# Decoder trunk on eight cores: first loads gated by the constants, three norms' sums and the pooled rows moved to VectorE

## The chip, the cores and the metric

The kernel runs as one program on the 8 cores of one Trainium2 chip. Each core takes one prompt of 2048 tokens and 16 of the 128 sample tokens. The time of a run is that of its slowest core, in device microseconds.

## What is computed

One layer of a decoder, for a prompt group and a sample group with the same weights:

```python
h = rmsnorm(x, g_mix); u = h @ w_in
a, val, gate = u[..., :512], u[..., 512:1024], u[..., 1024:]
glu = val * sigmoid(gate)
# group A: for channel group g with window w in (2, 4, 8, 16)
d = win_sum(a, w) / min(w, pos + 1) - a;  ya = (d @ w_map + b_map) * scale
# group B: causal depthwise convolution of width 31
y = conv(glu) + b_dw;  yb = silu(layernorm(y) * ln_g + ln_b)
x = x + concat(ya, yb) @ w_out
x = x + cross_attn(rmsnorm(x, g_attn), *mem_kv(mem, g_mem, w_k, w_v))
x = x + (silu(h2 @ w_gate) * (h2 @ w_up)) @ w_down      # h2 = rmsnorm(x, g_ffn)
y = rmsnorm(x, g_final)
```

The outputs are y for both groups, the states of pooling and convolution, and the memory's K and V.

## The kernel before

Each core's 16 + 2048 columns lie in five tiles (`TILES`): tiles 0 and 1 have 264 columns (tile 0's first 16 are the sample tokens), tiles 2 to 4 have 512. Pooling and convolution go by "quads" `q`: quad 0 is tiles 0 and 1, quads 1 to 3 are tiles 2 to 4. Every engine runs a program written out by hand, in order; semaphores join them, and one instruction that waits holds up all behind it on its engine. So the order of the calls at the end of each program is what sets the work around the change.

**Norm.** `squares` (L724) lets ScalarE square the 8 chunks of a tile into a buffer of two. The sum over chunks is made in one of three ways, chosen by `adder` (L143): "sums" gives each square to TensorE as an f32 matmul with ones (L355), "addv" adds them on VectorE and "addg" on GpSimd (`chunk_adds`, L1052), with one matmul behind (L359). `norm_rstd` takes Ln and Exp on ScalarE.

**Late tiles.** Tiles 0 to 2 are projected before their norm is known: `h_late` (L1088) only casts and multiplies by the gain; `gate` and `a_late` (L1096, L1116, L1122, VectorE) multiply the projection by 1/rms when they take it out of PSUM. Tiles 3 and 4 and the memory are normalised first by `h1` and `norm_rows` (L1076).

**Projection.** `w_in_pair(t, j)` (L391, L346) makes value and gate of channel group j in two PSUM banks, `w_in_a(t)` the four pooling groups. TensorE takes its 8 banks in turn, and `bank_for` waits for the instruction that empties the bank's last content. `glu` (L1164) multiplies value and sigmoid into G, `shifted` copies G to R by DMA, and `conv` (L426) is 128 narrow matmuls a quad.

**Pooling.** GpSimd's `windows(q)` makes for each channel group g the window sums by g + 1 adds (L1490) in the two buffers `pt`, then `pooled(q, g)`: a multiplication by 1/w (L1449; for the first 16 columns of quad 0 by a row of constants, L1447) and a subtraction of a (L1454) into H. `pool_map(q)` on TensorE takes them. `a_halo(q)` and the second add of group g wait for `pooled` of the group before.

**Other steps that are named later.** `sample_conv` (L1519 to L1531, GpSimd) is the convolution of the sample tokens; `ln_stats`, `ln_centre`, `ln_scale` (L1174 to L1196, VectorE) the layer norm; `out_adds` (L1203) the residual. Tile 4's x is loaded by SP late, since its place holds the sample states and tile 2's 1/rms; the load waits for `a_late(2)`.

## Time and profile before

| | us |
|---|---|
| median of 3 runs (lowest, highest) | 983.42 (982.29, 983.52) |
| the profiled execution, all cores | 985.22 |
| span of its slowest core, core 2 | 983.7 |
| spans of the other seven | 967.7 to 979.6 |

| engine | busy us | share of the span |
|---|---|---|
| TensorE, matmul | 873.7 | 89% |
| VectorE | 475.8 | 48% |
| ScalarE | 353.7 | 36% |
| GpSimd | 220.8 | 22% |

A timeline row gives the start, the length, engine, line, operation, destination and source, count, and in brackets the idle time of the engine before it and what ended it. All names of SBUF are `arena`, PSUM is `ps`. PE is TensorE, DVE VectorE, ACT ScalarE, POOL GpSimd. Lines are those of the kernel before.

### The profile page before, as it was taken

Reading aid. Unit: us, or ns where it says so; the run is one execution under the profiler, and the core shown is the slowest. Engines: PE = TensorE matmul, PEld = TensorE weight load, DVE = VectorE, ACT = ScalarE, POOL = GpSimd, SP = SyncE. Lnnn points to the kernel's source line nnn. Section 1 sums busy time; section 2 is a strip of 40 time slices with the busy share of each in tenths; the row PEclk is TensorE's granted clock in tenths of the full one; section 3 lists DMA queues with packets and bytes.
Section 4 is the critical chain, followed back from the end, with each engine's and each line's share of the span. In section 5 each row is a group of like instructions: output and inputs, shape, how many; then the busy total and the mean of one; then the engine's idle time right before and its main releaser. Section 6 shows DMA issues by size and latency. Waiting matters only on the chain.

```text
span 983.7 us, 15743 instructions; the slowest of 8 cores (967.7 to 983.7 us)
## 1 busy us (share of the span) xinstructions
PE 873.7 (89%) x5366; PEld 467.3 (48%) x5366; DVE 475.8 (48%) x882; ACT 353.7 (36%) x686; POOL 220.8 (22%) x258
## 2 busy tenths in 40 slices
PE   3767687799998799998989898999999999999984
PEld 2524335344555334444434357544485446744463
DVE  2456463815776564474546344233232334334755
ACT  2434565545645535545322222111111111113673
POOL 1060878462713234401100100100001000000240
PEclk9987889899999989999999999999999999999997
DMA  7991928056599733338626780530004400000223
GB/s 144 240 229 39 137 47 173 4 76 106 107 158 169 144 67 54 63 57 148 109 47 105 129 150 1 82 79 1 1 1 68 94 0 1 1 1 2 104 107 135
DMA packets 35613, 83.17 MB, mean 85 GB/s; under 512 B 3664, under 2 KB 20304, under 8 KB 34640
## 3 DMA queue, kind: packets, MB, share of 16 engines
q0 software_dynamic: 10368, 49.98, 29.6%
q1 hardware_dynamic: 25168, 32.20, 13.8%
q8 instruction: 45, 0.74, 0.3%
q14 instruction: 32, 0.26, 0.1%
HBM read 111.13 MB, written 12.12 MB: 125 GB/s over the span
## 4 chain that ended last, share of the span: by engine, by line
PE 69%; DMA 8%; ACT 7%; DVE 7%; issue 5%; POOL 2%; DVEq 0%; SPq 0%; ACTq 0%; POOLq 0%
PE ps L346 62%; DMA arena<-x 4%; PE ps L391 2%; DVE arena L1052 2%; POOL arena L1052 2%; DVE arena L1076 2%; DMA v_out<-arena 2%; PE ps L426 1%; DMA arena<-ck 1%; ACT arena L736 1%; PE ps L359 1%; ACT arena L859 1%; ACT L749 1%; DVE arena L1096 1%; DMA arena<-cv 1%
## 5 line engine op out<-in xcount | busy, mean ns | idle before, releaser
L346 PE MATMUL ps<-arena 128*128 128x512 bf16 (+3 forms) x4184 | 758.7, 342 | 35.3 <-DVE arena L1164 11.3
L346 PEld LDWEIGHTS ps<-arena 128*128 128x128 bf16 x4184 | 404.0, 100 | 380.4 <-issue 75.0
L1384 DVE TENSOR_TENSOR arena<-ps,arena 128x512 bf16<-128x512 f32 (+1 forms) x110 | 64.3, 587 | 214.6 <-PE ps L346 183.4
L990 ACT ACTIVATE arena<-ps 128x512 f32<-128x512 f32 (+1 forms) x110 | 56.0, 512 | 310.5 <-PE ps L346 310.0
L1219 DVE TENSOR_TENSOR arena<-arena,ps 128x512 f32<-128x512 f32 (+1 forms) x160 | 93.2, 584 | 65.1 <-PE ps L346 62.2
L736 ACT ACTIVATE arena<-arena 128x512 f32<-128x512 f32 (+2 forms) x152 | 80.6, 560 | 95.7 <-DVE arena L1052 47.0
L1052 DVE TENSOR_TENSOR arena<-arena 128x512 f32<-128x512 f32 (+1 forms) x87 | 60.4, 694 | 36.3 <-ACT arena L736 25.5
L1064 POOL TENSOR_TENSOR arena<-arena 128x512 f32<-128x512 f32 x16 | 20.3, 1309 | 188.0 <-ACT arena L752 188.0
L1547 POOL DMA_DIRECT2D arena<-w_ffn x22 | 11.7, 547 | 213.9 <-PE ps L346 205.2
L1052 POOL TENSOR_TENSOR arena<-arena 128x512 f32<-128x512 f32 (+1 forms) x35 | 42.1, 1204 | 75.1 <-ACT arena L736 61.8
L391 PE MATMUL ps<-arena 128*128 128x512 bf16 (+1 forms) x160 | 40.4, 389 | 17.7 <-DVE arena L1164 7.3
L1490 POOL TENSOR_TENSOR arena<-arena 128x526 f32<-128x526 f32 (+3 forms) x40 | 46.2, 1156 | 43.0 <-ACT arena L780 32.5
L1076 DVE SCALAR_TENSOR_TENSOR arena<-arena 128x512 bf16<-128x512 f32 (+2 forms) x64 | 44.5, 757 | 8.9 <-ACT arena L752 8.9
L859 ACT ACTIVATE arena<-ps,arena 128x256 bf16<-128x256 f32 x64 | 35.2, 560 | 30.1 <-DVE arena L1250 26.1
L1239 DVE TENSOR_REDUCE arena<-ps 128x2 f32<-128x512 f32 x32 | 21.7, 687 | 36.8 <-PE ps L346 36.7
L391 PEld LDWEIGHTS ps<-arena 128*128 128x128 bf16 x160 | 16.8, 107 | 38.8 <-issue 32.2
L1203 DVE TENSOR_TENSOR arena<-arena,ps 128x512 f32<-128x512 f32 (+1 forms) x40 | 22.0, 580 | 18.0 <-PE ps L346 17.7
L355 PE MATMUL ps<-arena 128*128 128x264 f32 x32 | 13.0, 549 | 19.0 <-ACT arena L736 18.9
L1212 DVE TENSOR_TENSOR arena<-arena,ps 128x512 f32<-128x512 f32 x32 | 21.5, 686 | 16.5 <-PE ps L346 16.4
L749 ACT ACT_TABLE_LOAD x11 | 14.1, 1283 | 40.4 <-PE ps L359 40.4
L426 PE MATMUL ps<-arena 128*32 128x512 bf16 x512 | 28.6, 379 | 0.0
L1449 POOL TENSOR_SCALAR arena<-arena 128x512 f32<-128x512 f32 (+1 forms) x16 | 25.1, 1571 | 2.7 <-POOL arena L1490 1.8
(129 smaller groups left out, 528.5 us busy)
## 6 DMA issues: line engine op xcount, KB each, us to landing
arena<-w_ffn POOLq DMA_DIRECT2D x22, 768.0 KB, 13.1
arena<-arena SPq DMA_DIRECT2D x32, 270.0 KB, 11.7
arena<-ck POOLq DMA_DIRECT2D x16, 512.0 KB, 6.7
arena<-cv POOLq DMA_DIRECT2D x16, 512.0 KB, 6.4
y<-arena SPq DMA_DIRECT2D x6, 1024.0 KB, 4.5
arena<-x SPq DMA_DIRECT2D x4, 1024.0 KB, 12.9
arena<-w_in POOLq DMA_DIRECT2D x6, 512.0 KB, 9.7
arena<-x SPq DMA_DIRECT2D x2, 1056.0 KB, 14.0
```

Of the source, the lines that this page charges most:

```text
L346: ins = e.matmul(out=out, lhsT=l, rhs=r, start=(i == 0), stop=(i == n - 1))
L391: i = e.matmul(out=bank(b)[:, 0:n], lhsT=w_in[:, 2 * j, k, :], rhs=rhs[k], start=(k == 0), stop=(k == 7))
L426: i = e.matmul(out=bank(b)[32 * h:32 * h + 32, :], lhsT=diag[:, 4 * c + h, k, :], rhs=R[:, c // 2, h, c % 2, 4 * k:4 * k + 512], start=(k ...
L736: e.activation(out=sq[:, k % 2, 0:n], in_=src[:, k, c0:c0 + n], func=AF.Square).then_inc(*S.up("sq", *key, k))
L859: e.activation(out=pr[p_slot(n)][:, h * 256:(h + 1) * 256], in_=bank(B_("ex", n, h // 2 * 2 + 1))[:, (h % 2) * 256:(h % 2) * 256 + 256], f ...
L990: e.activation(out=fsg[:, i_step % 2, 0:n], in_=bank(B_("silu", bk, t, j))[:, 0:n], func=AF.Silu).then_inc(*S.up("silu", bk, t, j))
L1052: e.tensor_tensor(out=t[:, 0:n], in0=sq[:, 0, 0:n] if k == 1 else t[:, 0:n], in1=sq[:, k % 2, 0:n], op=ALU.add).then_inc(*S.up(name, *key, k))
L1076: e.scalar_tensor_tensor(out=dst(k), in0=src[:, k, c0:c0 + n], scalar=col(gain + k), in1=acc[acc_of(key)][:, 0:n], op0=ALU.mult, op1=ALU.m ...
L1219: e.tensor_tensor(out=x, in0=x, in1=bank(B_("xf", bk, t, d))[:, 0:n], op=ALU.add).then_inc(*S.up("xf", bk, t, d))
L1384: e.tensor_tensor(out=inter[i_tile % 2][:, j, 0:n], in0=bank(B_("inter", bk, t, j))[:, 0:n], in1=fsg[:, i_step % 2, 0:n], op=ALU.mult).the ...
L1449: e.tensor_scalar(out=src[:, o:527], in0=src[:, o:527], scalar1=1.0 / w, scalar2=None, op0=ALU.mult).then_inc(*S.up("mean", q, g))
L1490: e.tensor_tensor(out=dst[:, lo:527], in0=src[:, lo:527], in1=src[:, lo - sh:527 - sh], op=ALU.add).then_inc(*(S.up("win", q, g) if last e ...
```

## The change

- **First loads.** Tile 1's x and the second part of w_in are issued once VectorE has made `diag` from the constants, not once tile 0's x has landed. The later parts of w_in and tile 2's x wait for other parts than before; the sample state for the convolution waits for the fifth part, not for tile 2's x. ScalarE does one square of a single constant first.
- **Sums.** `adder` gives tile 1 and the memory to VectorE, which has tiles 2 and 3 (and 4) already. TensorE's eight f32 matmuls of tile 1 become one.
- **Order.** On TensorE `w_in_a(0)` and `w_in_a(1)` come ahead of tile 2's pairs, tile 2's norm sum after two of its pairs, tile 3's norm sum in the middle of the convolution, and the memory's sum after tile 3's first pair. On VectorE `a_late(0)` and `a_late(1)` come ahead of tile 2's gates, and tile 2's cast is split about `a_late(1)`.
- **Pooled rows.** The division by w and the subtraction become one instruction on VectorE, `pooled`, placed between other steps. GpSimd keeps the window adds and, for quad 0, the multiplication of the first 16 columns, whose constants are now w / min(w, t + 1). Quad 0's windows and the sample convolution alternate on GpSimd.

```diff
 def adder(key):
-    if key in (("n1", 0), ("n1", 1)):
+    if key == ("n1", 0):
         return "sums"
-    return "addg" if key in (("mem", 0), ("n3", 2)) or key[0] == "n2" and key[1] else "addv"
+    return "addg" if key == ("n3", 2) or key[0] == "n2" and key[1] else "addv"
...
             e.wait_ge(*S.at("con"))
+            e.activation(out=sq[:, 0, 0:1], in_=con[:, C_EPS:C_EPS + 1], func=AF.Square).then_inc(*S.up("table"))
+            e.wait_ge(*S.at("table"))
             squares(("n1", 0), 0, 8, [("x0",)])
             norm_rstd(("n1", 0))
-            squares(("n1", 1), 0, 8, [("x1",)])
+            squares(("n1", 1), 0, 4, [("x1",)])
             sigmoid(0, 0)
+            squares(("n1", 1), 4, 8, [])
+            sigmoid(0, 1)
             norm_rstd(("n1", 1))
...
+            sigmoid(3, 0)
             conv_sample()
             ln_squares(0)
             ln_squares(1)
-            sigmoid(3, 0)
...
+            def pooled(q, gs=range(4)):
+                h0 = 16 if q == 0 else hcol(QT[q][0])
+                for g in gs:
+                    if g == 0:
+                        e.wait_ge(*S.at("a_ps", QT[q][-1], 3))
+                    e.wait_ge(*(S.at("head", g) if q == 0 else S.at("win", q, g)))
+                    e.scalar_tensor_tensor(out=H[:, g, h0:h0 + 512], in0=pt[:, WIN_AT[g], 15:527], scalar=1.0 / POOL_W[g],
+                                           in1=a[:, g, 15:527], op0=ALU.mult, op1=ALU.subtract).then_inc(
+                        *S.up("pooled", q, g))
...
-            a_late(0)
-            a_late(1)
             h1(3)
+            chunk_adds(e, S, ("mem", 0), 1, 8)
             norm_rows(("mem", 0), C_GMEM, lambda k: mnt[:, k // 2, k % 2, :], src=mem)
...
             a_late(2)
+            pooled(1)
             out_adds(0, range(4))
...
             glu(4, 0)
+            pooled(2, (0,))
             glu(4, 1)
+            pooled(2, (1,))
...
+            pooled(3, (0,))
             chunk_adds(e, S, ("n2", 0), 1, 8)
-            out_adds(3, range(8))
+            pooled(3, (1,))
+            out_adds(3, range(4))
+            pooled(3, (2,))
+            out_adds(3, range(4, 8))
+            pooled(3, (3,))
...
-            e.wait_ge(*S.at("x0"))
+            e.wait_ge(*S.at("diag"))
             load_w_in(1)
             e.wait_ge(*S.at("w_in0"))
             load_w_in(2)
             e.wait_ge(*S.at("w_in1"))
             load_w_in(3)
+            e.wait_ge(*S.at("w_in2"))
+            load_w_in(4)
             e.wait_ge(*S.at("w_in3"))
-            load_w_in(4)
             load_w_in(5)
-            sample_conv()
-            adds(("mem", 0), 1, 8)
+            for i in range(4):
+                windows(0, (i,))
+                sample_conv((i,))
...
             load_x(0)
-            e.wait_ge(*S.at("x0"))
+            e.wait_ge(*S.at("diag"))
             load_x(1)
-            e.wait_ge(*S.at("w_in1"))
+            e.wait_ge(*S.at("w_in2"))
             load_x_halves(2)
-            e.wait_ge(*S.at("x2b"))
+            e.wait_ge(*S.at("w_in4"))
             e.dma_start(out=sc[:, :, 0:30, :], in_=sc_d).then_inc(*S.dma("sc"))
```

VectorE from tile 2's cast to tile 2's last gate, before (L1088 is `h_late`, L1052 a chunk add, L1096 a gate or the scaling in `glu`, L1158 and L1164 `glu`):

```order
L1088 TENSOR_SCALAR arena<-arena 128x512 [waits x2b]
L1088 TENSOR_SCALAR arena<-arena 128x512 x3
L1052 TENSOR_TENSOR arena<-arena 128x512 [waits sq]
L1052 TENSOR_TENSOR arena<-arena 128x512 [waits addv,sq] x6
L1096 TENSOR_TENSOR arena<-ps,arena 128x512 [waits g_ps,norm_rstd,glu]
L1096 TENSOR_TENSOR arena<-ps,arena 128x512 [waits g_ps,glu]
L1096 TENSOR_TENSOR arena<-arena 128x512 [waits v_ps,sig]
L1158 COPY arena<-arena 128x30 [waits gated,rc0]
L1164 TENSOR_TENSOR arena<-ps,arena 128x512 [waits g_halo]
```

The same place now (L1099 is `h_late`, L1133 `a_late`, L1063 a chunk add, L1185 `pooled`, L1107 a gate or the scaling):

```order
L1133 TENSOR_TENSOR arena<-ps,arena 128x264 [waits a_ps] x4
L1099 TENSOR_SCALAR arena<-arena 128x512 [waits x2b]
L1099 TENSOR_SCALAR arena<-arena 128x512 x3
L1063 TENSOR_TENSOR arena<-arena 128x512 [waits sum,sq]
L1063 TENSOR_TENSOR arena<-arena 128x512 [waits addv,sq] x6
L1185 SCALAR_TENSOR_TENSOR arena<-arena 128x512 [waits a_ps,pool_mean]
L1107 TENSOR_TENSOR arena<-ps,arena 128x512 [waits g_ps,norm_rstd,glu]
L1107 TENSOR_TENSOR arena<-ps,arena 128x512 [waits g_ps,glu]
L1185 SCALAR_TENSOR_TENSOR arena<-arena 128x512 [waits pool_mean]
L1107 TENSOR_TENSOR arena<-arena 128x512 [waits v_ps,sig]
```

`a_late(1)` has moved ahead, and two `pooled` that wait for GpSimd (`pool_mean`) stand before the first GLU of tile 2.

GpSimd from quad 0's third group on, now (L1520 is a window add, L1527 the first 16 columns, L1553 to L1565 the sample convolution); before, each group's window adds stood behind all four sample convolutions and the memory adds:

```order
L1520 TENSOR_TENSOR arena<-arena 128x526 [waits a_dv,win]
L1520 TENSOR_TENSOR arena<-arena 128x524 [waits win_part,pooled]
L1520 TENSOR_TENSOR arena<-arena 128x520 [waits win_part]
L1527 TENSOR_TENSOR arena<-arena 128x16 [waits win]
L1553 TENSOR_TENSOR arena<-arena 128x496 [waits sc,glu_s,sample_sums]
L1561 TENSOR_TENSOR arena<-arena 128x240 [waits sample_sums]
L1561 TENSOR_TENSOR arena<-arena 128x128 [waits sample_sums]
L1561 TENSOR_TENSOR arena<-arena 128x64 [waits sample_sums]
L1561 TENSOR_TENSOR arena<-arena 128x32 [waits sample_sums]
L1561 TENSOR_TENSOR arena<-arena 128x16 [waits sample_sums]
L1565 TENSOR_SCALAR arena<-arena 128x16 [waits sample_sums]
```

The scaling and the subtraction are gone from this engine, and the second add of each group waits for an instruction of VectorE (`pooled`).

VectorE after `a_late(2)`, now (L1107 is `a_late(2)`, L1225 `out_adds`); before, the output adds stood right behind `a_late(2)`:

```order
L1107 TENSOR_TENSOR arena<-ps,arena 128x512 [waits a_ps,a_halo]
L1107 TENSOR_TENSOR arena<-ps,arena 128x512 [waits a_ps] x3
L1185 SCALAR_TENSOR_TENSOR arena<-arena 128x512 [waits a_ps,win]
L1185 SCALAR_TENSOR_TENSOR arena<-arena 128x512 [waits win] x3
L1225 TENSOR_TENSOR arena<-arena,ps 128x264 [waits o_ps] x4
```

Quad 1's four pooled rows, each behind a window sum of GpSimd, now stand between the two.

## Rows read from the trace of the kernel before

**Rows 1.** Windows, core 2: PE, PEld, DVE, ACT, POOL busy; TensorE clock, DMA share, GB/s.
```profile
0.00:200.00 200.00, 139.12 (x860) 74.91 (x861) 106.02 (x188) 93.13 (x164) 94.37 (x123) 0.88 0.61 125
200.00:983.70 783.70, 734.57 (x4507) 392.37 (x4505) 369.78 (x694) 260.58 (x522) 126.40 (x136) 0.97 0.39 74
```

**Rows 2.** Waits of TensorE, 0 to 330 us: total us, times, longest.
```profile
PE ps L355 <- ACT arena L736: 18.9, 2, 16.0
...
PE ps L346 <- DVE arena L1164: 11.3, 3, 6.0
...
PE ps L391 <- DVE arena L1164: 7.3, 2, 4.8
...
PE ps L346 <- DVE arena L1203: 6.2, 1, 6.2
...
PE ps L359 <- POOL arena L1052: 4.9, 1, 4.9
```

**Rows 3.** Timeline, VectorE and ScalarE at the first loads (start, us, instruction).
```profile
4.09 4.43 DVE L1269 TENSOR_TENSOR arena<-arena 128x4096 bf16<-128x4096 f32 x1 [4.09 <-DMA arena<-consts]
...
14.09 1.28 ACT L736 ACT_TABLE_LOAD   x1 [14.09 <-DMA arena<-x]
...
29.73 0.74 ACT L736 ACTIVATE arena<-arena 128x264 f32<-128x264 f32 x2 [6.01 <-DMA arena<-x]
```

**Rows 4.** Windows, as in rows 1, about the first loads.
```profile
10.00:16.00 6.00, 0.04 (x1) 0.08 (x1) 1.88 (x8) 1.90 (x3) 1.09 (x2) 1.00 0.38 98
16.00:30.00 14.00, 10.39 (x48) 6.55 (x48) 0.66 (x4) 3.83 (x10) 0.53 (x1) 1.00 0.95 210
```

**Rows 5.** Timeline of VectorE, tiles 0 to 2.
```profile
51.80 0.43 DVE L1164 TENSOR_TENSOR arena<-ps,arena 128x264 bf16<-128x264 f32 x1
...
71.88 1.29 DVE L1096 TENSOR_TENSOR arena<-ps,arena 128x512 f32<-128x512 f32 x2 [7.85 <-ACT arena L752]
...
87.30 0.68 DVE L1096 TENSOR_TENSOR arena<-arena 128x512 f32<-128x512 f32 x1
...
88.44 0.69 DVE L1164 TENSOR_TENSOR arena<-ps,arena 128x512 bf16<-128x512 f32 x1
```

**Rows 6.** Timeline of GpSimd: sample convolution, first and last, and quad 1's windows.
```profile
48.36 1.13 POOL L1519 TENSOR_TENSOR arena<-arena 128x496 f32<-128x496 f32 x1 [12.07 <-DMA arena<-sc]
...
68.25 0.33 POOL L1531 TENSOR_SCALAR arena<-arena 128x16 f32<-128x16 f32 x1 [0.17 <-POOL arena L1527]
...
148.02 1.06 POOL L1490 TENSOR_TENSOR arena<-arena 128x526 f32<-128x526 f32 x1 [6.00 <-DVE arena L1096]
```

**Rows 7.** Costliest groups (the page): GpSimd's window adds.
```profile
L1490 POOL TENSOR_TENSOR arena<-arena 128x526 f32<-128x526 f32 (+3 forms) x40 | 46.2, 1156 | 43.0 <-ACT arena L780 32.5
```

**Rows 8.** Timeline: `h1(3)`, the memory's last square, memory rows, `h1(4)`.
```profile
97.60 8.26 DVE L1076 SCALAR_TENSOR_TENSOR arena<-arena 128x512 bf16<-128x512 f32 x8 [3.21 <-ACT arena L752]
...
104.28 0.42 ACT L736 ACTIVATE arena<-arena 128x256 f32<-128x256 f32 x1 [0.71 <-POOL arena L1052]
...
111.51 3.34 DVE L1076 SCALAR_TENSOR_TENSOR arena<-arena 128x256 bf16<-128x256 f32 x8 [5.64 <-ACT arena L752]
...
186.63 9.52 DVE L1076 SCALAR_TENSOR_TENSOR arena<-arena 128x512 bf16<-128x512 f32 x8
```

**Rows 9.** Lines by form, VectorE, 420 to 600 us.
```profile
L1076 DVE SCALAR_TENSOR_TENSOR arena<-arena 128x512 bf16<-128x512 f32 x24 | 16.7, 746 | 0.0
```

**Rows 10.** Timeline of VectorE and ScalarE, tile 3 and the load of tile 4.
```profile
121.72 0.69 DVE L1164 TENSOR_TENSOR arena<-ps,arena 128x512 bf16<-128x512 f32 x1
...
131.82 0.69 DVE L1164 TENSOR_TENSOR arena<-ps,arena 128x512 bf16<-128x512 f32 x1
...
147.13 2.48 DVE L1096 TENSOR_TENSOR arena<-ps,arena 128x512 f32<-128x512 f32 x4
...
165.53 1.15 ACT L736 ACTIVATE arena<-arena 128x512 f32<-128x512 f32 x2 [7.57 <-DMA arena<-x]
...
166.78 1.33 DVE L1052 TENSOR_TENSOR arena<-arena 128x512 f32<-128x512 f32 x1 [8.32 <-ACT arena L736]
```

More of the change, by code:

```diff
@@ L1275, in vector_program @@
             gate(0, 0)
-            for i in range(1, 8):
-                gate(*GATES[i])
-                glu(*GATES[i - 1])
+            chunk_adds(e, S, ("n1", 1), 1, 4)
+            gate(0, 1)
+            glu(0, 0)
+            chunk_adds(e, S, ("n1", 1), 4, 8)
+            glu(0, 1)
+            gate(1, 0)
+            gate(1, 1)
+            glu(1, 0)
+            gate(0, 2)
+            glu(1, 1)
+            gate(1, 2)
+            glu(0, 2)
+            gate(0, 3)
+            glu(1, 2)
+            gate(1, 3)
+            glu(0, 3)
             glu(1, 3)
-            h_late(2)
+            a_late(0)
+            h_late(2, range(4))
+            a_late(1)
+            h_late(2, range(4, 8))
             chunk_adds(e, S, ("n1", 2), 1, 8)
+            pooled(0, (0,))
             gate(2, 0)
             gate(2, 1)
+            pooled(0, (1,))
             glu(2, 0)
@@ L1576, in gpsimd_program @@
             e.dma_start(out=w_out[:, 4:8], in_=w_out_d[:, 4:8]).then_inc(*S.dma("w_out1"))
-            windows(0)
             a_halo(1)
```

63 lines of the change are left out of this document (29 added, 34 removed).

## The prediction

> **What bounds the kernel now.** I read the busy shares by stretch first, then TensorE's waits, then the timelines about each wait. After 200 us TensorE is busy for 734.6 of 783.7 us at a mean clock of 0.97; before 200 us for only 139.1 of 200, at 0.88 [rows 1]. So some 61 us of idle time lie in the first fifth, and all the change's edits do too, but for the pooled rows of the last two quads. The waits say for what: 18.9 us for ScalarE's squares, of which 16.0 are the time until tile 0's x is there; 18.6 us for VectorE's GLU (L1164), which empties the banks that TensorE wants next; 6.2 us for the output adds (L1203); 4.9 us for GpSimd's sum of the memory's squares [rows 2]. What the change can win is a part of the 45 us beyond the first 16, plus what GpSimd costs VectorE.
>
> **First loads: -3.6 us.** `diag` starts at 4.1 and takes 4.4 us, so the new gate opens at 8.5; the old one opened when tile 0's x landed, at 14.1 [rows 3]. Of these 5.6 us not all are won, since the transfers share 16 engines: from 16 to 30 us these are 95% busy, so what has to land by then lands by its amount. From 10 to 16 us they are 38% busy, so 0.62 x 6 = 3.7 us lie unused [rows 4]. These the earlier issue fills. Tile 1's x, seen by ScalarE at 29.7 [rows 3], should come at 26.1. From below the gain is 0, if the second part of w_in only takes time from tile 0's x, which then lands later; from above 5.6. I take 3.6 as the row of the unused share is nearest. ScalarE's first table load, 1.28 us after x [rows 3], is taken ahead by the dummy square; it gives nothing, as the next step waits for tile 1's x.
>
> **Tiles 0 and 1 to the gates of tile 2: -3.3 us more.** Tile 1's norm now runs on VectorE's adds, two table changes and two sigmoids between its squares; by the lengths of these I get 10.9 us from x to 1/rms, much as now. But two of the eight GLUs are done ahead of it and not one, and none of the eight f32 matmuls, so the last GLU, which ends at 52.2 now [rows 5], ends at 46 to 48. TensorE does `w_in_a(0)` and `w_in_a(1)` in that time, where it stood waiting. VectorE then has `a_late`, the cast and seven adds, its order changed but not their number. The norm sum of tile 2 stands behind two pairs and not three, so the gates of tile 2 start at 65.0 and not at 71.9 [rows 5]: 6.9 us earlier, 3.6 of them from the loads.
>
> **Tile 2 to `h1(3)`: -4.9 us.** VectorE has four pooled rows more (0.75 us each when GpSimd is quiet [rows 9]), and they wait for GpSimd. Its chain: sample convolution took 68.6 - 48.4 = 20.2 us for four groups, 5.05 each [rows 6]; ten window adds of 1.16 us [rows 7] with 0.2 us of handoff, and four short multiplications, make 14.8. It starts after `a_late(1)`, at about 53, and all but the last sample group lie ahead of the fourth pooled row: 53.4 + 15.2 + 13.2 = 81.8. Then come that row and two GLUs of 1.8 us each (87.3 to 89.1 for the last [rows 5]), and `h1(3)` starts at 85.8 to 86. Now `a_late` follows the last GLU, and `h1(3)` starts at 97.6 [rows 5, 8]: 11.8 us earlier in all.
>
> **Memory's sum: +3.6 us.** GpSimd makes its adds beside `h1(3)`, the last of ScalarE's squares following them at 104.3 [rows 8]; VectorE makes them behind `h1(3)`. That is 6 us of `h1(3)` and seven adds of some 0.6 us, an estimate at half the width: the last square ends at about 96.2. From there to the memory rows it is 111.5 - 104.7 = 6.8 us [rows 8], and these steps stay: 103. The gain there is down to 8.2. What hid the adds is gone, but TensorE no longer stands for them: tile 3's first pair is ahead of the sum.
>
> **Layer norm of quad 0 and tile 3: -8.2 us.** Memory rows take 3.3 us [rows 8]. Now GLU (3,0) ends only at 122.4, as TensorE starts tile 3 after the memory's sum and ScalarE's sigmoid stands behind the layer norm's squares; then statistics and centring of both tiles and GLU (3,1) take until 132.5 [rows 10], while GpSimd runs windows beside them. In the changed kernel the pair is done by then and the sigmoid is ahead: GLU (3,0) at 107.6, 6 us of statistics without GpSimd, the next sigmoid, GLU (3,1) at 116.1. That is 16.4 us earlier in all.
>
> **VectorE against GpSimd: +1.9 us.** With two operands in SBUF, L1076 takes 0.75 us for 512 columns late in the kernel [rows 9], but 8.26 / 8 = 1.03 beside the memory adds and 9.52 / 8 = 1.19 beside windows [rows 8]. In the changed kernel GpSimd works from 53 to 86 us beside VectorE's adds and GLUs of tile 2. I take 1.9 us for it; the ends are 0 and 9 (20 such instructions at 0.44). The Trainium skill, "SBUF — State Buffer", section "Who interferes with whom", says that a VectorE instruction with two SBUF inputs and a GpSimd instruction that reads SBUF exclude each other for a whole instruction. This speaks against the change, since every pooled row is of this kind and stands among window adds. By that rule the term could reach a whole add for each; it is the last rival below. The rows show less than half an add each.
>
> **Quad 1's pooled rows: 0.** VectorE reaches them after `a_late(2)`, which ends at 149.6 now [rows 10], and stays until GpSimd has made ten adds, started at the first `a_late` as now (148.0 [rows 6]): some 12.5 us. The output adds are queued behind, and TensorE waits for those. But tile 4's x is issued at the end of `a_late(2)` too and reaches ScalarE at 165.5; VectorE idles 8.3 us for it until 166.8 [rows 10]. So the pooled rows fill that wait: 12.5 against 17.2 us. TensorE fills its 8 banks meanwhile. The cover is 4.7 us less four output adds of 0.4; beyond it each microsecond costs one.
>
> **`h1(4)`: -2.8 us.** It takes 9.52 us beside windows [rows 8] and TensorE takes each chunk as it comes. GpSimd now stops after two adds until `pooled(2, (0,))`, which stands behind GLU (4,0). Two instructions at 1.2 and six at 0.75 make 6.7. Ends: 0 and 3.9.
>
> The rest I cost at nothing: quads 2 and 3 have pooled rows in VectorE's idle time; w_k is issued some 9 us later behind the windows, but wanted 45 us later. TensorE is the bound there, and all of that moves as one piece.
>
> **Sum.** -3.6 - 3.3 - 4.9 + 3.6 - 8.2 + 1.9 + 0 - 2.8 = -17.3 us. The profiled execution took 985.2, 1.8 more than the median of the runs, 983.4. 985.2 - 17.3 = 967.9, on the median 966.1; I say 966.0. The terms' ends added in quadrature about give +-8. The measurement tells 0.2% of this kernel, 2 us, from no change.
>
> **Rivals.**
> - *The early loads bring nothing.* The issue is 5.6 us earlier, but w_in's second part and tile 1's x take turns with tile 0's x on the same engines, and tile 1's x lands where it did. For it: 95% busy right after; against: 38% before. Then -13.7: 969.7. The Trainium skill, "DMA: Bandwidth & Descriptors", section "Queues, rings and completion order", lets each engine go round between the queues packet by packet; that tile 0's x is then slowed is by this rule, and no row of before has both queues at it from 8.5 us on.
> - *Stop and go.* VectorE and GpSimd hold each other up in tile 2, at the 9 us end, and in quads 1 and 2. -17.3 + 7.1 + 2 = -8.2: 975.2. For it: 1.19 against 0.75 us.
> - *VectorE is held in quad 1's pooled rows.* If GpSimd's adds and the handoffs take 18 us and not 12.5, or tile 4's x comes sooner, the output adds start late and TensorE stands with full banks: some +5: 971.
> - *More than said.* TensorE's clock is at its lower level (1.2 of 2.4 GHz) for 12% x 2 = 24% of the first 200 us [rows 1]; with fewer pauses it stays up. 5 to 6 us more: 960.
> - *Slower.* Each VectorE instruction with two SBUF operands waits a window add out: the 20 of them between 53 and 86 us, at 1.16 us [rows 7], are 23.2 us in place of the 1.9 of the sum, and the change costs 4: -17.3 - 1.9 + 23.2 = +4.0, 987.4. It turns the gain around from a mean wait of 19.2 / 20 = 0.96 us on. This is what the rule of "SBUF — State Buffer" in the Trainium skill would do if each found an add just begun. Against it: the 16 instructions of `h1(3)` and `h1(4)` beside a busy GpSimd grew by 0.28 and 0.44 us [rows 8, 9], the worst case by half of the add.
>
> **Chances.** My forecast, within 4 us or so: 0.44. Early loads bring nothing 0.15, stop and go 0.16, held in quad 1 0.11, more than said 0.08, slower 0.05, no change to within 0.2% 0.01. The range takes in my forecast's own cases, the first three rivals and most of the fourth, 0.9 in all less the tails of each: 957 to 976.5. Faster by over 0.2%: 0.44 + 0.15 + 0.16 + 0.11 + 0.08 = 0.94; I give 0.93, as the sum is of many steps, within 0.2% 0.02, slower 0.05.
>
> **What would show it.** In the changed kernel's profile: tile 1's x at ScalarE at 26 us; gates of tile 2 at 65; the fourth pooled row starting at 82 and bound by GpSimd; `h1(3)` at 86, the memory rows at 103, GLU (3,1) done at 116; output adds of tile 0 about 13 us after `a_late(2)`, and VectorE still waiting for tile 4's x behind them; `h1(4)` in 7 us. Wrong would be: tile 1's x at 29, or GpSimd idle before the window adds with VectorE waiting at L1185 for over 3 us in tile 2, or TensorE's wait for the output adds (L1203) longer than 6.2 us.

## The result and the profile after

The changed kernel takes 977.18 us, the median of 4 runs (976.37 to 977.88), beside 983.47 for the kernel before (982.29 to 984.42, 4 runs): a ratio of 0.9943, 95% interval 0.9922 to 0.9963. That is 6.3 us faster where 17 were forecast, and just outside the range. Some executions of these kernels ran with one die at a lower clock and took longer: the medians here and below hold them, the ratios leave them out. The time is that of the slowest of eight cores, so the spans come first (kernel before, then the changed one; the profiled execution of each):

```profile
core 0: 968.9 us, clock 0.961
core 1: 978.0 us, clock 0.956
core 2: 983.7 us, clock 0.954
...
core 6: 967.7 us, clock 0.966
core 7: 975.8 us, clock 0.956
```

```profile
core 0: 975.7 us, clock 0.959
core 1: 968.3 us, clock 0.961
core 2: 966.1 us, clock 0.961
...
core 6: 976.0 us, clock 0.963
core 7: 967.6 us, clock 0.962
```

Core 2, on which the sum was made, gained 17.6 us; cores 0 and 6 lost 7 and 8. The mean of the eight spans went from 975.0 to 969.9, so on the mean core the change is worth 5 us and not 17. Starts in us, forecast against core 2 and the mean of the eight cores (one profiled execution each):

| milestone | core 2 before | forecast | core 2 after | mean before | mean after |
|---|---|---|---|---|---|
| tile 1's x at ScalarE / VectorE (mean) | 29.7 | 26 | 26.35 | 30.5 | 28.1 |
| gates of tile 2 | 71.9 | 65 | 71.2 | 70.0 | 73.1 |
| `h1(3)` | 97.6 | 86 | 95.8 | 96.0 | 97.6 |
| memory rows | 111.5 | 103 | 112.1 | 109.9 | 113.8 |
| GLU (3,1) starts | 131.8 | 115.4 | 127.5 | 129.7 | 129.9 |
| `h1(4)` | 186.6 | | 177.8 | 182.1 | 180.9 |
| the samples' sum (L614) | 241.4 | | 228.9 | 236.7 | 231.4 |
| from there to the end | 742.3 | | 737.2 | 738.3 | 738.5 |

On the mean core nothing is gained up to GLU (3,1); the 5.3 us come behind it. Core 2 reached its 17.6 by other ways than forecast: 5.1 of it lie behind the samples' sum, where the change moves only quad 3's pooled rows and the mean did not move, and its stretch from the last GLU of tile 3 to `h1(4)`, in which it waits for tile 4's x, had been 2 us longer than the mean core's.

TensorE's waits on core 2 after, 0 to 330 us (total us, times, longest), answer to [rows 2]:

```profile
PE ps L355 <- ACT arena L739: 17.6, 3, 17.3
PE ps L359 <- DVE arena L1063: 13.9, 4, 5.8
PE ps L346 <- DVE arena L1175: 5.9, 2, 3.5
...
PE ps L346 <- DVE arena L1225: 3.0, 3, 1.5
...
PE ps L391 <- DVE arena L1175: 2.7, 1, 2.7
```

The waits for the GLU (18.6 before) fell to 5.9 + 2.7 = 8.6, and those for the output adds from 6.2 to 3.0. In their place stand 13.9 us for VectorE's sums of squares (L1063), 5.8 of them for tile 1. VectorE in tile 2 (start, us, instruction, idle time and releaser), for [rows 5]:

```profile
55.87 3.24 DVE L1099 TENSOR_SCALAR arena<-arena 128x512 bf16<-128x512 f32 x4
59.04 1.18 DVE L1063 TENSOR_TENSOR arena<-arena 128x512 f32<-128x512 f32 x1
61.04 0.69 DVE L1063 TENSOR_TENSOR arena<-arena 128x512 f32<-128x512 f32 x1 [0.83 <-ACT arena L739]
...
63.64 1.62 DVE L1063 TENSOR_TENSOR arena<-arena 128x512 f32<-128x512 f32 x1 [0.17 <-DVE arena L1063]
...
71.19 1.29 DVE L1107 TENSOR_TENSOR arena<-ps,arena 128x512 f32<-128x512 f32 x2 [3.60 <-ACT arena L755]
...
90.39 1.48 DVE L1185 SCALAR_TENSOR_TENSOR arena<-arena 128x512 bf16<-128x512 f32 x1 [0.99 <-POOL arena L1527]
...
95.80 5.52 DVE L1087 SCALAR_TENSOR_TENSOR arena<-arena 128x512 bf16<-128x512 f32 x8
```

The same add takes 0.69, 1.18 or 1.62 us, as GpSimd works beside it or not. The fourth pooled row comes at 90.4, not 82, though VectorE waits only 1.0 us for it: VectorE itself is late. Behind it, what no step of the forecast named (SyncE's queue, GpSimd, VectorE):

```profile
95.39 2.44 SPq L1724 DMA_DIRECT2D arena<-arena  x4
97.87 0.60 SPq L1725 DMA_DIRECT2D conv_s<-arena  x1
98.62 0.74 SPq L1728 DMA_DIRECT2D pool_s<-arena  x1
99.52 12.35 SPq L1706 DMA_DIRECT2D arena<-arena  x8
```

```profile
94.98 0.33 POOL L1565 TENSOR_SCALAR arena<-arena 128x16 f32<-128x16 f32 x1 [0.17 <-POOL arena L1561]
...
96.58 0.56 POOL L1608 DMA_DIRECT2D arena<-w_out  x1
```

```profile
112.06 3.25 DVE L1087 SCALAR_TENSOR_TENSOR arena<-arena 128x256 bf16<-128x256 f32 x8 [6.08 <-ACT arena L755]
118.68 0.18 DVE L1169 COPY arena<-arena 128x30 bf16<-128x30 bf16 x1 [3.36 <-DMA arena<-arena]
```

L1706 are the eight copies of tile 2's gated rows into `R`, from which TensorE convolves. On SyncE they stand behind a wait for the whole sample convolution, which ended at 68.6 before [rows 6] and now ends at 95.3, and right behind the two stores of states that follow it. GLU (3,0), which overwrites `G`, waits for them. In the kernel before, on core 2 too, the copies waited for TensorE's convolution instead, and were issued in half the time:

```profile
98.38 6.09 SPq L1671 DMA_DIRECT2D arena<-arena  x8
```

```profile
107.52 0.56 POOL L1572 DMA_DIRECT2D arena<-w_out  x1
```

The first half of the output weights (`w_out`, 1 MB) was loaded 9 us behind the start of the copies there, since GpSimd made the memory's adds first; now it is loaded ahead of them, at 96.6. On all eight cores the copies' issue takes 6.0 to 6.1 us before and 10.6 to 12.4 now, and starts at 96.8 and 101.7 on the mean.

Quad 1 and `h1(4)`, for [rows 8, 10]:

```profile
141.84 2.47 DVE L1107 TENSOR_TENSOR arena<-ps,arena 128x512 f32<-128x512 f32 x4
144.24 1.31 DVE L1185 SCALAR_TENSOR_TENSOR arena<-arena 128x512 bf16<-128x512 f32 x1
...
156.62 0.69 DVE L1185 SCALAR_TENSOR_TENSOR arena<-arena 128x512 bf16<-128x512 f32 x1 [4.90 <-POOL arena L1520]
157.23 1.44 DVE L1225 TENSOR_TENSOR arena<-arena,ps 128x264 f32<-128x264 f32 x4
158.59 0.68 DVE L1063 TENSOR_TENSOR arena<-arena 128x512 f32<-128x512 f32 x1
...
177.82 6.18 DVE L1087 SCALAR_TENSOR_TENSOR arena<-arena 128x512 bf16<-128x512 f32 x8
```

Output adds start 13.0 us after the first pooled row, and `h1(4)` takes 6.18 us in place of 9.52. None of the three signs that the prediction named for being wrong is there: tile 1's x is at 26.35, VectorE waits 1.0 us at L1185 in tile 2, and TensorE waits 3.0 us for the output adds.

### The profile page after: what moved, and what is told of

The parts are those of the page before. It is cut to its first block, busy times and chain, and to the rows that moved or that the text cites. A ratio compares the mean times of both kernels' runs of the same rounds, so it can differ in the third digit from the quotient of the medians.

```text
span 976.0 us, 15633 instructions; the slowest of 8 cores (966.1 to 976.0 us)
## 1 busy us (share of the span) xinstructions
PE 855.5 (88%) x5282; PEld 460.8 (47%) x5352; DVE 482.0 (49%) x912; ACT 353.3 (36%) x687; POOL 172.6 (18%) x219
## 4 chain that ended last, share of the span: by engine, by line
PE 65%; DVE 9%; DMA 8%; ACT 6%; issue 6%; POOL 3%; SPq 2%; DVEq 0%; ACTq 0%; POOLq 0%
PE ps L346 60%; DVE arena L1063 3%; DMA arena<-x 2%; DMA v_out<-arena 2%; PE ps L426 1%; POOL arena L1520 1%; DVE arena L1087 1%; DMA arena<-arena 1%; DMA arena<-ck 1%; POOL arena L1063 1%; PE ps L359 1%; ACT arena L862 1%; ACT arena L739 1%; DMA arena<-cv 1%; PE ps L391 1%
## 5 line engine op out<-in xcount | busy, mean ns | idle before, releaser
L346 PE MATMUL ps<-arena 128*128 128x512 bf16 (+3 forms) x4121 | 746.5, 340 | 34.2 <-DVE arena L1175 6.5
L1435 DVE TENSOR_TENSOR arena<-ps,arena 128x512 bf16<-128x512 f32 (+1 forms) x110 | 64.3, 587 | 216.3 <-PE ps L346 186.6
L1063 DVE TENSOR_TENSOR arena<-arena 128x512 f32<-128x512 f32 (+2 forms) x101 | 67.0, 663 | 26.3 <-ACT arena L739 13.7
L1520 POOL TENSOR_TENSOR arena<-arena 128x526 f32<-128x526 f32 (+3 forms) x40 | 45.9, 1147 | 120.2 <-ACT arena L783 33.5
L1075 POOL TENSOR_TENSOR arena<-arena 128x512 f32<-128x512 f32 x16 | 20.1, 1297 | 187.5 <-ACT arena L755 187.5
L391 PE MATMUL ps<-arena 128*128 128x512 bf16 (+1 forms) x154 | 37.1, 366 | 11.3 <-DVE arena L1087 6.5
L1063 POOL TENSOR_TENSOR arena<-arena 128x512 f32<-128x512 f32 x28 | 35.6, 1272 | 43.4 <-ACT arena L739 31.1
L1087 DVE SCALAR_TENSOR_TENSOR arena<-arena 128x512 bf16<-128x512 f32 (+2 forms) x64 | 38.3, 661 | 6.1 <-ACT arena L755 6.1
L359 PE MATMUL ps<-arena 128*128 128x512 f32 (+2 forms) x28 | 15.7, 650 | 19.9 <-DVE arena L1063 19.9
L355 PE MATMUL ps<-arena 128*128 128x264 f32 x16 | 6.8, 592 | 23.6 <-ACT arena L739 23.5
L1225 DVE TENSOR_TENSOR arena<-arena,ps 128x512 f32<-128x512 f32 (+1 forms) x40 | 21.8, 581 | 10.3 <-PE ps L346 10.3
## 6 DMA issues: line engine op xcount, KB each, us to landing
arena<-w_ffn POOLq DMA_DIRECT2D x22, 768.0 KB, 13.3
```

The lines of the kernel that those rows point to most:

```text
L346: ins = e.matmul(out=out, lhsT=l, rhs=r, start=(i == 0), stop=(i == n - 1))
L359: e.matmul(out=bank(b)[:, 0:n], lhsT=onesf, rhs=acc[acc_of(key)][:, 0:n], start=True, stop=True).then_inc(*S.up("sum", *key))
L391: i = e.matmul(out=bank(b)[:, 0:n], lhsT=w_in[:, 2 * j, k, :], rhs=rhs[k], start=(k == 0), stop=(k == 7))
L1063: e.tensor_tensor(out=t[:, 0:n], in0=sq[:, 0, 0:n] if k == 1 else t[:, 0:n], in1=sq[:, k % 2, 0:n], op=ALU.add).then_inc(*S.up(name, *key, k))
L1087: e.scalar_tensor_tensor(out=dst(k), in0=src[:, k, c0:c0 + n], scalar=col(gain + k), in1=acc[acc_of(key)][:, 0:n], op0=ALU.mult, op1=ALU.m ...
L1435: e.tensor_tensor(out=inter[i_tile % 2][:, j, 0:n], in0=bank(B_("inter", bk, t, j))[:, 0:n], in1=fsg[:, i_step % 2, 0:n], op=ALU.mult).the ...
```

## Experiments

Each is the changed kernel with the edit shown, unless it says otherwise. Means are over the eight cores of one profiled execution; one kernel profiled twice (the last of the list) gave `h1(3)` at 95.1 and 93.6 and the samples' sum at 222.7 and 223.4, so a mean tells some 1.5 us. Ratios are to the kernel before on the same chip; the changed kernel's is 0.9943.

### GpSimd beside VectorE in tile 2

**GpSimd's work cut.**
```diff
-                        e.tensor_tensor(out=dst[:, lo:527], in0=src[:, lo:527], in1=src[:, lo - sh:527 - sh], op=ALU.add
+                        n = 47 if q == 0 else 527
+                        e.tensor_tensor(out=dst[:, lo:n], in0=src[:, lo:n], in1=src[:, lo - sh:n - sh], op=ALU.add
...
-                        e.tensor_tensor(out=ect[:, 0:m - k, :], in0=ect[:, 0:m - k, :], in1=ect[:, k:m, :], op=ALU.add).then_inc(
+                        e.tensor_tensor(out=ect[:, 0:1, :], in0=ect[:, 0:1, :], in1=ect[:, 1:2, :], op=ALU.add).then_inc(
```
Quad 0's window sums and the sample convolution are left out but for a few columns, and quad 0's pooled rows read `a` in place of the window sums (not shown), so pooling and the samples' results are not those of the layer.

> The changed kernel with GpSimd's work in the third tile cut down: window sums of quad 0 on 32 columns or fewer of 527, the sampled convolution's product on 2 of 31 taps and its sums on one; the pooled rows of quad 0 read another buffer of the same kind. So those results are left out; VectorE's instructions, their order and their waits stay. Theory A (GpSimd, by slowing and holding VectorE, costs most of the missing time): adds of tile 2 at 0.69 us each, no wait for window sums, rows of the fourth tile at 89 to 91 us (mean of the cores; 95.5 to 97.6 otherwise), fourth product of the fourth tile at 130 to 132, as SyncE's queue is freed early too; time 965 to 968. Theory B (VectorE's own queue is what is late): rows of the fourth tile at 93 or later, and the gain behind it only that of the copies: 970 to 972.

967.06 us, 0.9857 (0.9823 to 0.9891). `h1(3)` on the mean at 87.3, below what either theory said; the fourth product of tile 3 starts at 132.4. On core 2 the gates of tile 2 are at 67.2, the fourth pooled row at 81.8, `h1(3)` at 86.0, the memory rows at 102.3: but for the gates the forecast's 82, 86 and 103. Groups by form of VectorE on core 2, 50 to 96 us (50 to 91 in the second): busy us, mean ns; the changed kernel, then this one:

```profile
L1063 DVE TENSOR_TENSOR arena<-arena 128x512 f32<-128x512 f32 x14 | 14.0, 997 | 3.2 <-ACT arena L739 1.7 <-DVE arena L1063 1.6
L1099 DVE TENSOR_SCALAR arena<-arena 128x512 bf16<-128x512 f32 x8 | 4.9, 675 | 0.0
L1185 DVE SCALAR_TENSOR_TENSOR arena<-arena 128x512 bf16<-128x512 f32 x4 | 3.5, 882 | 1.0 <-POOL arena L1527 1.0
L1107 DVE TENSOR_TENSOR arena<-arena 128x512 f32<-128x512 f32 x4 | 3.2, 809 | 0.9 <-ACT arena L769 0.9
L1175 DVE TENSOR_TENSOR arena<-ps,arena 128x512 bf16<-128x512 f32 x4 | 2.8, 692 | 0.8 <-DVE arena L1169 0.5
```

```profile
L1063 DVE TENSOR_TENSOR arena<-arena 128x512 f32<-128x512 f32 x14 | 9.8, 701 | 3.2 <-ACT arena L739 1.7 <-DVE arena L1063 1.6
...
L1099 DVE TENSOR_SCALAR arena<-arena 128x512 bf16<-128x512 f32 x8 | 3.3, 479 | 0.0
L1107 DVE TENSOR_TENSOR arena<-arena 128x512 f32<-128x512 f32 x4 | 2.8, 693 | 0.9 <-ACT arena L769 0.9
L1175 DVE TENSOR_TENSOR arena<-ps,arena 128x512 bf16<-128x512 f32 x4 | 2.8, 692 | 0.8 <-DVE arena L1169 0.5
L1185 DVE SCALAR_TENSOR_TENSOR arena<-arena 128x512 bf16<-128x512 f32 x4 | 2.7, 682 | 0.0
```

The changed kernel loses 4.2 us in the adds, 1.6 in the casts, 0.8 in the pooled rows, 0.4 in the gates' scaling and 0.6 in the four halo copies (L1169, 331 against 180 ns): 7.6 us of longer instructions. 1.0 more is waiting, and 1.2 come since its stretch begins later, which is not GpSimd's doing in tile 2. Together 9.8, the whole distance from 86.0 to 95.8. Theory A is shown.

**Window sums ahead of the sample convolution.**
```diff
-            for i in range(4):
-                windows(0, (i,))
-                sample_conv((i,))
+            windows(0)
+            sample_conv()
```


> The changed kernel with GpSimd's window sums of quad 0 all ahead of the sampled convolution instead of in turns with it. Theory A (the pooled rows on VectorE wait for the window sums because these stand in turns with the convolution): the four pooled rows come by 76 us instead of 90, the third tile's gates end 5 to 8 us sooner, the fourth tile's rows start at 90 instead of 97.6 (mean of the cores), and 2 to 5 us of it reach the end: 972 to 975. Theory B (VectorE's own queue with its slowed adds is what is late in this stretch, the pooled rows are not): fourth tile's rows within 2 us of 97.6, time within 1 us of 977.

996.8 us, 1.0109 (1.0051 to 1.0167): neither. The half of A on tile 2 came in part: `h1(3)` at 92.7 where it said 90, adds at 0.69 us while GpSimd waited. But the sample convolution then ends near 107 us, and SyncE's queue with it (core 2, SyncE and VectorE):

```profile
111.29 19.15 SPq L1705 DMA_DIRECT2D arena<-arena  x8
```

```profile
136.56 0.18 DVE L1169 COPY arena<-arena 128x30 bf16<-128x30 bf16 x1 [23.00 <-DMA arena<-arena]
```

A wait of 23 us in place of 3.4: the miss shows what the next group tests. Both halves of the output weights are loaded beside these copies (issued at 108.1 and 115.6 on core 2), and their issue takes 17.8 to 19.9 us on the eight cores.

**Sample convolution first.**
```diff
-            for i in range(4):
-                windows(0, (i,))
-                sample_conv((i,))
+            sample_conv()
+            windows(0)
```
and each pooled row of quad 0 one place later on VectorE, the fourth behind `h1(3)`.

> The changed kernel with GpSimd's sampled convolution all ahead of the window sums of quad 0 (as far as that piece goes, the order before the change), and each pooled row of quad 0 one place later on VectorE, the fourth behind the fourth tile's rows. Theory A (what held the end of the fourth tile is SyncE's queue behind the sampled convolution, which here ends at 70 to 73 us instead of 95): the fourth tile's first product waits for no DMA, rows of the fourth tile start at 92 to 95 (mean of the cores, 97.6 in the changed kernel), fourth product of the fourth tile at 134 to 138 instead of 143.7; time 968 to 972, at least as fast as with the copies moved ahead (972.7). Theory B (GpSimd's work, wherever it stands, slows VectorE in this stretch by as much): rows at 97 to 98, and only what the copies gave, 972 to 974.

970.92 us, 0.9907 (0.9875 to 0.9940). `h1(3)` at 93.9, last product of tile 3 at 136.5: theory A. GpSimd had idled 25.4 us until `a_late(1)` on core 2; some of the convolution, a quarter on core 2 and half on core 6, now fits in there.

**`a` of two tiles behind tile 2's gates again**, on TensorE and VectorE; windows of quad 0 behind the sample windows, their pooled rows between tile 3's products. VectorE's part, without the pooled rows:
```diff
-            a_late(0)
-            h_late(2, range(4))
-            a_late(1)
...
+            glu(2, 3)
+            a_late(0)
+            a_late(1)
             h1(3)
```


> The changed kernel with a of the first two tiles behind the third tile's gates again, on TensorE and on VectorE; the sampled convolution alone ahead, the window sums of quad 0 behind the sampled windows again (some 113 to 130 us), the pooled rows of quad 0 on VectorE between the fourth tile's products. Early loads, sums of tile 1 and of the memory on VectorE, pooled rows on VectorE stay. Theory A (the move bought the order at the price of a held VectorE, and gives nothing): gates of the third tile at 66 to 68, rows of the fourth at 93 to 95, as with the convolution first (93.9), time 969 to 972. Theory B (the move itself is worth 2 to 4 us since TensorE has the products while VectorE sums): rows of the fourth tile at 96 to 98, time 974 to 977.

977.22 us, 0.9962 (0.9928 to 0.9995). Gates of tile 2 at 68.3 and `h1(3)` at 94.4, as A said, but `a_late(2)` at 143.3 and not 137.1 as with the convolution first: the window sums and pooled rows of quad 0, now at 114 to 142 us, hold each other up and `a_late(2)` behind them. So it is theory B's time, by another way. With the memory's sum back on GpSimd and two rows later:

> The kernel with a back behind the third tile's gates, and in it the memory's sum on GpSimd right behind the sampled convolution and quad 1's last two pooled rows behind output adds. Memory rows 2 to 3 us sooner than without these two, the samples' sum 1 to 3 us sooner: if a back is as good as the convolution first, 966 to 969; if it loses the 3 us, 970 to 973.

978.08 us, 0.9955 (0.9931 to 0.9979): nothing gained.

### SyncE's queue and the copies

**Copies first.** SyncE issues half of the copies ahead of the wait, the other half behind `cyp`:
```diff
+            shifted(1, (0,))
             e.wait_ge(*S.at("cy_s", 3))
             for i in range(4):
                 e.dma_start(out=cyp[32 * i:32 * i + 32], in_=cys[i:128:4]).then_inc(*S.dma("cyp"))
+            shifted(1, (2,))
...
-            shifted(1)
```


> The changed kernel with one thing in another order on SyncE: the copies of the third tile's gated rows (R, four for the first two groups) ahead of the wait for the sampled convolution, the other four right behind its small transfer, the two stores of states last. Theory A (that wait, which now ends at 95 instead of 69 us, holds the copies, and the first product of the fourth tile waits 3.4 us for them and the layer norms behind it): the wait of the fourth tile's first product on a DMA is gone, its products 0 to 3 end 3 to 5 us sooner, and the time falls by 2 to 5 us to 972 to 975. Theory B (what follows is bound by TensorE's convolution or by VectorE's queue, and the copies only look late): the wait moves to another releaser, time within 1 us of 977.

972.72 us, 0.9883 (0.9849 to 0.9917): theory A. GLU (3,0) starts at 116.2 on the mean and not 121.4, the samples' sum at 226.9 and not 231.4.

**Output weights later.** Their first half is loaded behind the memory rows, not at 96.6 us:
```diff
-            e.dma_start(out=w_out[:, 0:4], in_=w_out_d[:, 0:4]).then_inc(*S.dma("w_out0"))
             sample_windows()
             pooled_sample()
             e.wait_ge(*S.at("h", "mem", 0, 7))
+            e.dma_start(out=w_out[:, 0:4], in_=w_out_d[:, 0:4]).then_inc(*S.dma("w_out0"))
```


> The changed kernel with one transfer moved: the load of the output weights' first half (1 MB) issued behind the memory's rows instead of at 96.6 us, just before SyncE issues the eight copies of the third tile's gated rows. Theory A (in the kernel with the memory's sum on GpSimd, 969.3, the copies issued in 7.6 us instead of 12.4 because this load came after them, and that is most of its 8 us): the copies issue in 7.5 to 9 us, the fourth tile's first product stands at 114 to 117 us instead of 121.4 (mean of the cores), time 970 to 973. Theory B (the memory's sum, taken off VectorE, made the gain): the first product stays at 121, time within 1.5 us of 977.

971.22 us, 0.9897 (0.9859 to 0.9936): theory A. The copies start as late as in the changed kernel, but on core 2:

```profile
99.59 7.72 SPq L1706 DMA_DIRECT2D arena<-arena  x8
```

```profile
115.41 0.17 DVE L1169 COPY arena<-arena 128x30 bf16<-128x30 bf16 x1
```

12.35 us have become 7.72, and no wait is left. Either repair is enough: the copies were late by the queue and slow by the load beside them. The stores of states (1.4 MB) still run beside these; where they were issued at 71 and 90 us, in the kernel before, the copies took 6.1.

**Memory's sum on GpSimd**, behind its windows and convolution:
```diff
-    return "addg" if key == ("n3", 2) or key[0] == "n2" and key[1] else "addv"
+    return "addg" if key in (("mem", 0), ("n3", 2)) or key[0] == "n2" and key[1] else "addv"
```


> The changed kernel with the squares of the memory summed on GpSimd behind its window sums and sampled convolution (from 95 us) instead of on VectorE behind the fourth tile's rows. Theory A (the seven serial adds on VectorE cost the path 3 to 4 us): memory rows at 109 to 111 instead of 113.8 (mean of the cores), and up to 2 us of it at the end: 975 to 976. Theory B (rows and adds are not what the path waits for here; the copies behind SyncE's queue are): memory rows may move, the fourth tile's first product stays at 121 to 122, time within 1 us of 977. Theory C (GpSimd gets there later than VectorE did): memory rows at 115 or later, 978 to 980.

969.27 us, 0.9893 (0.9853 to 0.9932): more than any theory said. The memory rows come at 109.3, but here too the weights' load comes late, at 103.7 us on core 6, when most of the copies are issued (from 98.5 on, in 7.6), and GLU (3,0) starts at 113.9, beside 115.1 with that load alone moved. So at most some 1 us is the sum's own, less than these means tell, and the ratios (0.9893 and 0.9897) don't tell the two apart.

### The first loads and the small terms

**Loads alone**, on the kernel before (GpSimd's part, then SyncE's):
```diff
-            e.wait_ge(*S.at("x0"))
+            e.wait_ge(*S.at("diag"))
             load_w_in(1)
...
-            e.wait_ge(*S.at("x0"))
+            e.wait_ge(*S.at("diag"))
             load_x(1)
-            e.wait_ge(*S.at("w_in1"))
+            e.wait_ge(*S.at("w_in2"))
             load_x_halves(2)
-            e.wait_ge(*S.at("x2b"))
+            e.wait_ge(*S.at("w_in4"))
```

> The kernel before with only the gates of the first loads changed. Theory A (early loads delay the first rows by 3 us and bring the second rows only 2.4 us sooner): second rows at 28, gates of the third tile and all behind it within 1 us of before, 982 to 985. Theory B (the forecast's term of 3.6 us for the loads holds by itself): 979 to 981. Theory C (the slowest core pays for a late first tile): 985 to 988.

0.9994 (0.9960 to 1.0027), nearest to theory A. Tile 0's x lands 4.4 us later (18.3 for 13.9), tile 1's 3.6 sooner (26.9 for 30.5); the gates gain 1.2, `h1(3)` 1.3, the samples' sum 0.9, each within the 1.5 us that a mean tells. Behind the samples' sum this one execution took 743.4 us on the mean, 5 more than before, for which no run shows a cause. **Loads undone**, the same lines the other way in the changed kernel:

> The changed kernel with its first loads gated as before the change (the second tile's rows and chunk 1 of the input weights behind the first tile's rows, and so on); all else as changed. Theory A (the early loads take their share of the DMA engines from the first tile's rows, and the slowest core pays: it had the first rows at 23 us where the mean core had them at 16.9 and every core of the kernel before at 14): first rows at 14 us on every core, second rows at 29 to 30, the gates of the third tile within 1 us of the changed kernel's 73.1 (mean of the cores) and 2 to 5 us sooner on the slowest core; time 974 to 976. Theory B (the early loads do what was forecast, and the loss is behind them): gates of the third tile 2 us later, 978 to 980.

979.39 us, 0.9956 (0.9935 to 0.9976); gates at 76.5, 3.4 later, the samples' sum at 234.5, 3.1 later. So theory B by the milestones; but the ratios lie 1.3 us apart and the intervals overlap, so that in the time the loads' worth is not told from nothing.

**Tile 1's squares on TensorE:**
```diff
-    if key == ("n1", 0):
+    if key in (("n1", 0), ("n1", 1)):
         return "sums"
...
-            chunk_adds(e, S, ("n1", 1), 1, 4)
...
-            chunk_adds(e, S, ("n1", 1), 4, 8)
```

> The changed kernel with the second tile's squares summed on TensorE again (eight products with ones) instead of by seven adds on VectorE. Theory A (TensorE idles 5.8 us for these sums, and runs the pairs behind that at half clock for some 6 us, which costs 3 us more than the 4 to 5 us of products that it saves): gates of the third tile at 69 to 71 us instead of 73.1 (mean of the cores), h1 of the fourth at 95 to 96, time 974 to 976. Theory B (the forecast: the adds fit into VectorE's gaps and TensorE gains its products' time): gates of the third tile 2 to 4 us later, 978 to 981.

977.24 us, 0.9937 (0.9916 to 0.9959). Gates at 70.9, as A said, but the four other kernels with the changed one's loads and its sum of tile 1 that are told above (copies first, output weights later, memory's sum) or below (pooled rows back) have them at 70.8 to 72.1 too: neither theory's time came. The move of this sum gives and costs nothing that these runs can tell; TensorE's 5.8 us of idle time stand in for its products.

**Pooled rows of quads 1 to 3 back on GpSimd**, the `pooled(1)` to `pooled(3)` of VectorE out:
```diff
+                    if q >= 1:
+                        pooled_g(q, g)
```
behind each group's window sums, `pooled_g` being the two instructions that GpSimd had before the change.

> The changed kernel with the pooled rows of quads 1 to 3 computed on GpSimd again (two instructions each, behind their window sums), those of quad 0 still on VectorE. Theory A (the 5 us that the changed kernel gains come behind the fifth tile's load, from these rows): the leg from the fifth tile's rows to the samples' sum is 54 to 55 us again (50.5 in the changed kernel, 54.6 before), time 980 to 983. Theory B (they come from the fifth tile's earlier load and faster rows of it): the leg stays at 50 to 51, the time within 1.5 us of 977.

980.64 us, 0.9993 (0.9966 to 1.0019): theory A. `h1(4)` takes 9.53 us again on core 2, and from its start to the samples' sum 54.4 us pass on the mean and not 50.5. This is the part of the change that carries its gain, some 5 us by the ratios.

**Quad 1's last two pooled rows later** (on the kernel with the copies first):
```diff
-            pooled(1)
+            pooled(1, (0, 1))
             out_adds(0, range(4))
+            pooled(1, (2,))
             chunk_adds(e, S, ("n1", 4), 1, 4)
             out_adds(0, range(4, 8))
+            pooled(1, (3,))
```


> The kernel with the copies moved ahead (972.7), and in it the third and fourth pooled rows of quad 1 behind the first four output adds of the first tile and behind the other four. Theory A (VectorE is held 9.7 us in quad 1's pooled rows, and the output adds and the fifth tile's sums wait behind it): first output add at 149 to 151 instead of 154.5, fifth tile's rows 2 to 3 us sooner, time 969 to 971. Theory B (the fifth tile's squares come at 155.6 and bound what follows, so the hold is cover as was forecast): first output add sooner, fifth tile's rows within 0.7 us of 176.3, time within 1 us of 972.7.

971.70 us, 0.9906 (0.9870 to 0.9942) beside 0.9883, not told apart. Output adds come 7.9 us sooner, `h1(4)` 0.2: theory B. VectorE's hold there is covered.

### The best whole

> A sum of three edits: sampled convolution first (970.9 alone), memory's sum on GpSimd behind the window sums (969.3 alone), quad 1's last two pooled rows behind output adds (1 us or nothing alone). If the two first repair the same thing (SyncE's copies late), they do not add: 967 to 970, the fourth tile's first product at 110 to 112. If the memory's sum has a gain of its own: 963 to 966, first product at 110 or earlier.

968.20 us, 0.9863 (0.9828 to 0.9897).

> Copies moved ahead on SyncE (972.7 alone), memory's sum on GpSimd (969.3 alone), quad 1's last two pooled rows later. If the memory's sum gains only by giving the copies an undisturbed transfer, 968 to 970; if it has a gain of its own, 964 to 967. Against the kernel with the convolution first it keeps the third tile's loss (fourth tile's rows at 95 to 96 instead of 93.9), so it should be 1 to 2 us behind that one.

969.66 us, 0.9887 (0.9851 to 0.9924), beside 0.9883 and 0.9893 for two of its edits alone: these repairs don't add, as they mend the same wait. For the kernel ahead of it the intervals leave open how far its edits add (0.9863, beside 0.9907 and 0.9893 alone). That kernel once more, in more executions:

> The kernel with the convolution first, memory's sum on GpSimd and quad 1's last pooled rows later, once more in five rounds: 966 to 970, 0.985 to 0.988 of the kernel before, that is 8 to 10 us under the changed kernel's 977.

969.23 us, 0.9864 (0.9835 to 0.9893). It beats both kernels: the interval lies below the changed kernel's (0.9922 to 0.9963).

## Why the prediction was wrong

- **The base.** The sum took core 2's waits for the kernel's. Core 2 was 8.7 us over the mean core, by waits and a tail that were its own on that execution; in 66 executions of the kernel before that ran beside the experiments, the slowest core was 6.3 over in the median. After the change another core is the slowest, at 976.0, 6.1 over the mean. That core 2 gained the 17.6 was luck, by terms other than the forecast's, and it doesn't bear the forecast out: the mean core gained 5.1.
- **"I take 1.9 us" for VectorE against GpSimd.** This term was mis-sized; it measured 8.6 on core 2 (7.6 of longer instructions, 1.0 of waiting), and with GpSimd quiet `h1(3)` comes 9.8 us sooner there, 10.3 on the mean, 1.2 and up to 1.7 of which lie ahead of the stretch. The prediction's own rows said so: 0.28 to 0.44 us [rows 8, 9] by 20 instructions is 5.6 to 8.8, and nothing stood for the 1.9. The casts, with one input, and the halo copies were not among the 20, but slowed too. The rival "stop and go" had this size and its 975.2 comes nearest, though its part in quads 1 and 2 did not happen.
- **"GLU (3,0) at 107.6".** Missed on core 2 by 12 us, and a new mechanism that no rival named is in it. The forecast had worked out that the sample convolution would end after 81 us and not at 68.6, and asked only what VectorE would lose. SyncE's queue waits for its end, with the copies behind; and the memory's adds, gone from GpSimd, no longer hold the output weights' load back from the copies. 9.1 of the 12 us are already there at the memory rows (112.1 against 103), 3.4 are the wait for the copies. With either repair the time falls by some 4.5 to 6 us.
- **First loads, -3.6.** Tile 1's x came at 26.35 on core 2, right. That it is worth 3.6 is not borne out: 1.2 at the gates, 0.9 at the samples' sum and nothing in the time, in the old order; in the new one 3.4 and 3.1 at these marks, 1.3 in the time with overlapping intervals. Tile 0's x, which the term of 3.6 left where it was, is delayed by 3 us on the mean, and by 9 on core 6 (23.0), the slowest of the profiled execution.
- **Tiles 0 and 1, -3.3.** Missed: the last GLU ended at 50.7 on core 2, not at 46 to 48. The sum on VectorE leaves TensorE idle for 5.8 us, in place of the f32 products, and the pairs behind it run at the lower level (1.2 GHz), a granted clock of 0.50 (windows of core 2, the clock the third column from the end):

```profile
36.00:40.00 4.00, 4.00 (x17) 2.58 (x17) 0.92 (x3) 2.22 (x4) 0.00 (x0) 0.50 1.04 233
42.00:46.00 4.00, 4.00 (x38) 3.49 (x36) 2.96 (x9) 0.85 (x2) 0.00 (x0) 1.00 0.98 294
```

  17 products in 4 us, and 38 later. With GpSimd quiet the gates were at 67.2 and not at 65.0, in a stretch that began 1.2 us sooner, so 2 to 3 us of this step's miss of 6.2 stay without GpSimd.
- **Memory's sum.** From `h1(3)` to the rows 16.3 us, forecast 17: right in size, though the rows come 9 us later than forecast with all ahead of them.
- **Layer norm and tile 3.** From the memory rows to GLU (3,1) 15.4 us, forecast some 12.4; 3.4 of these are the wait for the copies.
- **Quad 1's pooled rows, 0, and `h1(4)`, -2.8.** Both right: 13.0 us until the output adds, -3.3 for `h1(4)`. VectorE no longer waits for tile 4's x there, which the prediction had expected; to let the output adds go 7.9 us sooner gained nothing, so this costs nothing.
- **"More than said".** Not seen: the clock in core 2's first 200 us was 0.91, beside 0.88 [rows 1].

The forecast's 17.3 stand against 5.3 at the samples' sum on the mean core. With GpSimd quiet, which frees SyncE's queue too, 9.7 more come (up to 1.7 of them by tile 1's x, which landed sooner in that execution), and 2.3 are left, where a wait of 2.7 us for the copies still stands on core 2.

The Trainium skill, "SBUF — State Buffer", section "Who interferes with whom", says that VectorE contends with GpSimd by an instruction with two SBUF inputs or in a two-port mode, which casts and copies can enter, and not by others; the one that comes second waits for the other's end. The trace agrees: inputs in SBUF slowed (701 to 997 ns, casts 479 to 675), those from PSUM not (692 and 692). Its worst case did not come: the mean add lost 0.3 us and none of the 14 over 0.93, less than a window add (1.05 to 1.58).

What stays open: why tile 0's x lands at 13.3 on one core and 23.0 on another with the same issue times, and how transfers slow the issue of the copies. It takes 6.1 us alone, 7.7 beside the stores of states, 12.4 with one load of 1 MB besides and 19.2 with two; only the load between 7.7 and 12.4 was moved by itself.

## What to carry to other kernels

A step moved on one engine moves every wait on its last signal: list who waits for it, the DMA queues first, and what stands behind that wait. Ask also what an engine that is now free sooner issues next, and beside what. A helper engine's time is not free for an engine whose instructions grow beside it: take the excess that the rows show times the count of instructions beside it, and put a smaller number only with a reason. And where the metric is the slowest of several cores, make the sum on the mean core, and keep the slowest one's own waits out of the gain.
